# Twenty weight buffers, one scatter of whole rows per expert, the last down product as an ordinary block, and 8192-byte weight packets in a mixture-of-experts layer

## The chip, the cores and the metric

The kernel runs on one core of one Trainium2 chip. The metric is the device time of one execution in microseconds (us), lower is better; a kernel is judged by the median of its runs. The engines are named as in the profile: PE (TensorE matmuls), PEld (its weight loads), DVE (VectorE), ACT (ScalarE), POOL (GpSimd) and SP (SyncE), which here only issues DMAs. On-chip memory is SBUF, matmuls write to PSUM, and DRAM holds inputs, weights and outputs.

## What is computed

One trunk layer of a diffusion backbone on 512 latent and 128 context tokens of width 1024, all in float32. The first half (modulation, two attention mixers, output projection) is not touched by the change. The second half is a mixture of 16 experts in which each expert chooses its own tokens, 64 latent and 16 context rows, then a final norm:

```
aff = softmax(h @ w_router)                       # h = rms_norm(x)*(1+scale2)+shift2
gates, idx = top_k(aff.T, cap)                    # per expert: 64 latent, 16 context tokens
xe = h[idx]
a = xe @ w_gate[e];  u = xe @ w_up[e]             # 1024 x 1024 weights, f32, 16 experts
ye = (silu(a) * u) @ w_down[e] * gates
x  = x + gate2 * scatter_add(ye, idx)
y  = rms_norm(x, g_final)
```

## The kernel before

The part that matters is the expert stage, from about 605 us to the end. The three weight matrices of an expert (4 MB each) are read as four chunks of 1 MB, 192 chunks in all. SP issues them in the order of use (L710) into 16 SBUF buffers (`ESLOT`); they show in the trace as `early`, `late` and `raw`. A chunk holds 256 rows of a matrix, two for each of the 128 partitions: partition p has rows p and 128+p, so each partition's part is read as two packets of 4096 bytes. SP waits until PE has used the chunk that was in the buffer (`s_half`).

PE works by blocks of one matrix, 192 matmuls each (`expert_block`, L1196): g (gate), u (up) and d (down). The order is g0, u0, then for n = 1 to 15 the three blocks g(n), d(n-1), u(n), and at the very end d15, which stands apart as `side_product` (L1262) with matmuls of 512 columns. The 80 rows of an expert are three sets: 32 latent, 32 latent and 16 context rows in a set of 32. Each set stands in PSUM as four column quarters on four groups of 32 partitions, so one DVE operation on 128 x 256 handles a whole set, whose rows are spread over the four groups.

Per expert the other engines do this, each engine strictly in its written order:

- DVE: `output(n-1)` (L2127) multiplies the down product by gate and modulation into `y_q`, one operation per set; `tokens_turned(n+1)` (L2106, L2107) transposes the gathered rows `xg` into `xt` and copies the gates; `hidden(n)` (L2113, L2115) multiplies silu(gate) by up and transposes the result into `ht`.
- ACT: `silu(n)` (L1572); `scaled(n+1)` (L1563), 16 activations that turn `xt` into `xe`, which g(n+1) needs.
- POOL: `fetch` (L2337) gathers token rows from `x2_dram`; `scatter` (L2349) adds `y_q` into `x1_dram` with three indirect DMAs of 128 quarter rows (1 KB each).

So g(n+1) on PE cannot begin before the end of the chain d(n-1) on PE, `output(n-1)` and `tokens_turned(n+1)` on DVE, `scaled(n+1)` on ACT; the block u(n) runs on PE meanwhile.

Ahead of this stage, ACT writes the normalised tokens `xn_p` (L1543) and stores them to `x2_dram` (L1553) while weights already stream in; the first gathers read that store. At the end, SP reads the sums back as `x_f` (L722) after expert 14's scatter, ACT and DVE norm them (`finish`, L2150, L2152), expert 15's rows are added directly (`last_rows`) and POOL writes them out (L2376, L2378).

Of the kernel before, what the change touches and what calls it, by code (L numbers as in the profile page):

```python
# [51 lines left out]
ESLOT = 16  # L52
# [69 lines left out]
X1_STORED = 16 * (2 * NT + 1)  # L122
# [5 lines left out]
def chunk_of(kind, n):  # L128

    return {"g": 12 * n - 4, "d": 12 * n + 12, "u": 12 * n + 4}[kind]  # L130
# [98 lines left out]
def build(nc, x_prompt, x_sample, cache_attn_k, cache_attn_v, cache_diff_k, cache_diff_v, c, c_ctx,  # L229
# [5 lines left out]
    with ctx:  # L235
# [11 lines left out]
        scale2 = sb("scale2", [P, KD, 2])  # L247
        vec_t = sb("vec_t", [P, 81])
# [12 lines left out]
        gate_z = sb("gate_z", [P, 1])  # L261
        rows = sb("rows", [P, SETS, NE], U32)
        rows_z = sb("rows_z", [P, 1], U32)
        rows_c = sb("rows_c", [P, 1], U32)
        ss_l = sb("ss_l", [P, 4])
# [3 lines left out]
        def at(name, offset, shape, dt=F32):  # L269
            size = 4  # L270
            for n in shape[1:]:
# [60 lines left out]
        gate2 = at("gate2", 61440, [P, D])  # L332
# [39 lines left out]
                                                                 32768, 40960, 49152))]  # L372
# [3 lines left out]
        y_q = at("y_q", 2048, [P, 2, SETS, 256])  # L376
        bias_q = at("bias_q", 61440, [P, 256])
        y_z = at("y_z", 2048, [P, D])
# [7 lines left out]
        x1_dram = nc.dram_tensor("x1_dram", [TOK + CAPC, D], F32).ap()  # L386

        x1_quarters = x1_dram.rearrange("t (g n) -> (t g) n", g=4)
        x2_dram = nc.dram_tensor("x2_dram", [TOK + CAPC, 4, QROW], F32).ap()
        x2_quarters = x2_dram.rearrange("t g n -> (t g) n")  # L390
        g2_dram = nc.dram_tensor("g2_dram", [2, D], F32).ap()

# [6 lines left out]
        s_tab = sem("s_tab"); s_tab2 = sem("s_tab2"); s_vec = sem("s_vec"); s_x = [sem(f"s_tokens{t}") for t in range(NT)]  # L399
# [5 lines left out]
        s_silu = sem("s_silu"); s_vect = sem("s_vect"); s_ct = sem("s_ct"); s_xta = sem("s_xta"); s_xtd = sem("s_xtd")  # L405
        s_row = sem("s_row"); s_post = sem("s_post"); s_mod = sem("s_mod"); s_scale = sem("s_scale")
        s_lamw = sem("s_lamw"); s_lame = sem("s_lame"); 
# [18 lines left out]
        s_lgt = sem("s_lgt"); s_rt = sem("s_rt"); s_x2e = sem("s_x2e"); s_x2d = sem("s_x2d"); s_sub = sem("s_sub")  # L426
        s_sexp = sem("s_sexp"); s_affn = sem("s_affn"); s_afft = sem("s_afft"); s_affc = sem("s_affc")
        s_rowf = sem("s_rowf"); s_rowt = sem("s_rowt")
        s_quarter = sem("s_quarter"); s_affp = sem("s_affp"); s_x2out = sem("s_x2out"); s_g2 = sem("s_g2")
# [169 lines left out]
        def groups(eng, body):  # L599

            body(0, True, False)
            with eng.Fori(1, NG - 1) as i:
                body(i, False, False)
            body(NG - 1, False, True)

        def blocks(i, first):

            for e in range(EG):
                yield "g", e, 0 if first and e == 0 else chunk_of("g", e)
                if e or not first:  # L610
                    yield "d", e - 1, chunk_of("d", e - 1)
                yield "u", e, chunk_of("u", e)

        def done(i, kind, e):

            if kind == "g" and e == 0 and isinstance(i, int) and i == 0:
                return DENSE_HALVES + 4
            return DENSE_HALVES + i * GC + chunk_of(kind, e) + 4

        @block.sync  # L620
        def _(sp):
# [58 lines left out]
            def weights(i, kind, e, c0, first):  # L680
                for q in range(4):
                    c = c0 + q
                    if first and c == 2:
# [3 lines left out]
                    if first and c == 9:  # L687
# [3 lines left out]
                        sp.dma_start(x1_dram[TOK:TOK + CAPC, :], x_r[0:CAPC, 0, :]).then_inc(s_x1out, 16)  # L691
                    if not first or c >= ESLOT:
                        sp.wait_ge(s_half, i * GC + DENSE_HALVES + c - ESLOT + 1)
# [16 lines left out]
                    sp.dma_start(expert_chunk(c), expert_rows(i * EG + e, kind, q)).then_inc(s_slot[c % ESLOT], 16)  # L710

            def body(i, first):
                for kind, e, c0 in blocks(i, first):
                    weights(i, kind, e, c0, first)

            body(0, True)
            with sp.Fori(1, NG) as i:
                body(i, False)
            weights(NG, "d", -1, chunk_of("g", 0), False)
            sp.wait_ge(s_scat, 48 * (NE - 1))  # L720
# [8 lines left out]
        def expert_raw(c, i):  # L729
            return 16 * ((GC // ESLOT) * i + c // ESLOT + 1)  # L730

        @block.tensor
        def _(pe):
# [121 lines left out]
            pe.wait_ge(s_silu, 1)  # L855
            pe.transpose(bank(5, 0, 81), vec[:, :], ident[0:81, 0:81]).then_inc(s_vect, 1)
            pe.wait_ge(s_ct, 1)
# [309 lines left out]
            pe.wait_ge(s_affn, 1)  # L1167
            for t in range(NT):
                mm = pe.transpose(ps[0:NE, 512 + t * P:512 + (t + 1) * P], aff_n[:, t, 0:NE], ident)
            mm.then_inc(s_afft, 1)  # L1170
# [28 lines left out]
            def spread_columns(w, q):  # L1199

                return w.rearrange("p (j q a) -> p j q a", q=4, a=32)[:, :, q, :]
# [4 lines left out]
            def expert_block(i, kind, e, c0, first):  # L1206
                if kind == "g":
                    if e or not first:
                        pe.wait_ge(s_silu2, i * EG + e)
                        pe.wait_ge(s_xe, i * EG * KD + e * KD)  # L1210
                    else:
                        pe.wait_ge(s_affc, 1)
                elif kind == "u":
                    if e or not first:
                        pe.wait_ge(s_hm, i * EG + e)
                    else:
                        pe.wait_ge(s_rows, 5)
                else:
                    pe.wait_ge(s_ht2, i * EG + e + 1)
                    if first and e == 0:  # L1220
                        pe.wait_ge(s_gate2, 1)
                    else:
                        pe.wait_ge(s_yg, i * SETS * EG + SETS * e)
                if first and (kind, e) == ("g", 0):
                    for v in range(SETS):
                        for k in range(KD):
                            c = c0 + k // 2
                            pe.wait_ge(s_slot[c % ESLOT], expert_raw(c, i))
                            pe.wait_ge(s_xe0, v * KD + k + 1)
                            mm = set_product(bank(v, 0, 256), xe[:, 0, v], expert_chunk(c)[:, k % 2, :], spread_columns, k)  # L1230
                            if v == SETS - 1 and k % 2 == 1:
                                mm.then_inc(s_half, 1)
                    return
                for k in range(KD):
                    c = c0 + k // 2
                    if k % 2 == 0:
                        pe.wait_ge(s_slot[c % ESLOT], expert_raw(c, i))
                    w = expert_chunk(c)[:, k % 2, :]
                    if kind == "d":
                        set_product(bank(6, 0, 256), ht2[:, 0], w, quarter_columns, k)  # L1240
# [1171 lines left out]
```

## Time and profile before

| what | value |
|---|---|
| median of 3 runs | 1182.05 us (1178.09 to 1182.22) |
| profiled execution | 1175.39 us |
| its span (first to last instruction) | 1173.6 us |
| mean granted clock of PE | 0.986 |
| PE busy | 1104.6 us (94%) |
| DVE busy | 449.3 us (38%) |
| ACT busy | 367.7 us (31%) |
| POOL busy | 200.1 us (17%) |
| DMA traffic | 303.46 MB, 253 GB/s over the span |

The page gives the busy time of each engine, the chain of work that ended last and groups of equal instructions by line. A timeline row gives the start, the length, the instructions (xN for N in a row that are shown as one) and, in brackets, how long the engine had been idle before and what ended that idle time. PE's matmuls are recorded with modelled ends, so its pace is best read from the starts of blocks. The chain of waits names at each time the work that the end depended on.

### The profile page before, as it was taken

What the parts mean: (1) busy time and instruction counts of PE and PEld (TensorE: products, weight loads), DVE (VectorE), ACT (ScalarE), POOL (GpSimd) and SP (SyncE); (2) the same over time, 40 slices, a digit from 0 to 9 for tenths busy, and PEclk for the clock granted to TensorE, in tenths of its full rate; (3) what the DMA queues carried; (4) which work ended last, traced back from release to release, by engine and by line L of the source; (5) the groups of instructions that cost most, each with busy time, mean ns of one, the idle gap of its engine ahead of it and who ended that gap; (6) DMA issues with size and microseconds to landing.
All of it is one profiled execution on the core that took longest, in us unless ns stands there. A gap on an engine that the chain in (4) does not pass through costs nothing.

```text
span 1173.6 us, 28123 instructions
## 1 busy us (share of the span) xinstructions
PE 1104.6 (94%) x12399; PEld 797.6 (68%) x12399; DVE 449.3 (38%) x755; ACT 367.7 (31%) x818; POOL 200.1 (17%) x237
## 2 busy tenths in 40 slices
PE   6999999999999999999979999999999998999883
PEld 4679877778876777777857777777777555555540
DVE  4574458889957142244373110111111110101113
ACT  4333337777743212112244012222221121012103
POOL 1343450000000000010014022222222221121210
PEclk9999999999999999999997999999999999999997
DMA  9952242111052434549398999999999999999985
GB/s 365 305 199 72 73 94 47 31 35 34 9 221 69 153 137 144 179 155 358 126 367 312 411 395 397 395 395 396 396 396 395 396 399 411 398 385 397 379 319 196
DMA packets 117016, 303.46 MB, mean 259 GB/s; under 512 B 27817, under 2 KB 34818, under 8 KB 116386
## 3 DMA queue, kind: packets, MB, share of 16 engines
q1 hardware_dynamic: 104256, 273.21, 61.3%
q0 software_dynamic: 11472, 20.99, 6.9%
q10 hardware_dynamic: 1170, 7.48, 1.5%
q8 instruction: 98, 1.61, 0.5%
q14 instruction: 20, 0.16, 0.0%
HBM read 276.78 MB, written 19.64 MB: 253 GB/s over the span
## 4 chain that ended last, share of the span: by engine, by line
PE 71%; DMA 16%; DVE 5%; ACT 3%; issue 2%; SPq 2%; ACTq 0%; POOL 0%; DVEq 0%; POOLq 0%
PE ps L1196 29%; DMA late<-in_w_exp_down_dram 10%; PE ps L765 9%; PE ps L766 9%; PE ps L767 9%; PE ps L991 3%; PE ps L975 2%; DVE neg_max L1810 2%; SPq L710 2%; DMA raw<-in_w_exp_down_dram 2%; PE ps L1014 1%; DMA x_dram<-xn_p 1%; PE ps L1010 1%; DVE q_lo_t L1802 1%; DMA raw<-in_w_in_dram 1%
## 5 line engine op out<-in xcount | busy, mean ns | idle before, releaser
L1196 PE MATMUL ps<-late,xe 128*32 128x256 f32 x3648 | 200.3, 379 | 1.0 <-DMA late<-in_w_exp_gate_dram 1.0
L1196 PEld LDWEIGHTS ps<-late,xe 128*32 128x32 f32 x3648 | 133.6, 110 | 64.7 <-DMA late<-in_w_exp_gate_dram 2.9
L1563 ACT ACTIVATE xe<-xt,mod_t,scale 128x64 f32<-128x64 f32 x240 | 78.0, 413 | 184.8 <-DVE gates L2107 184.8
L2127 DVE SCALAR_TENSOR_TENSOR y_q<-ps,gates,gate_q 128x256 f32<-128x256 f32 x45 | 19.0, 478 | 303.2 <-PE ps L1196 303.2
L2349 POOL DMA_INDIRECT x_dram<-y_q,rows x45 | 71.4, 1587 | 373.6 <-DVE y_q L2127 364.4
L765 PE MATMUL ps<-w_hi,ht 128*128 128x512 f32 (+1 forms) x320 | 124.8, 390 | 0.0
L766 PE MATMUL ps<-raw_lo,ht 128*128 128x512 f32 (+1 forms) x320 | 121.8, 381 | 0.0
L767 PE MATMUL ps<-w_hi,ht 128*128 128x512 f32 (+1 forms) x320 | 121.8, 381 | 0.0
L1196 PE MATMUL ps<-late,ht 128*32 128x256 f32 x1920 | 109.4, 380 | 9.0 <-DMA late<-in_w_exp_down_dram 8.9
L1196 PEld LDWEIGHTS ps<-late,ht 128*32 128x32 f32 x1920 | 68.3, 110 | 47.4 <-DMA late<-in_w_exp_down_dram 14.8
L1196 PE MATMUL ps<-raw,xe 128*32 128x256 f32 x1632 | 92.2, 381 | 3.4 <-DMA raw<-in_w_exp_gate_dram 3.4
L527 DVE TENSOR_TENSOR raw_lo<-raw,w_hi 128x1024 fp32r<-128x1024 f32 x48 | 57.7, 1225 | 80.4 <-ACT w_hi L522 79.7
L522 ACT ACTIVATE w_hi<-raw 128x1024 fp32r<-128x1024 f32 x48 | 48.8, 1052 | 117.8 <-DMA raw<-in_w_in_dram 68.3
L1196 PEld LDWEIGHTS ps<-raw,xe 128*32 128x32 f32 x1632 | 59.9, 111 | 33.3 <-DMA raw<-in_w_exp_gate_dram 5.2
L1572 ACT ACTIVATE h_t<-ps 128x768 f32<-128x768 f32 x16 | 13.0, 811 | 204.2 <-PE ps L1196 204.2
L765 PEld LDWEIGHTS ps<-w_hi,ht 128*128 128x128 f32 x320 | 60.2, 188 | 16.4 <-issue 5.2
L767 PEld LDWEIGHTS ps<-w_hi,ht 128*128 128x128 f32 x320 | 60.1, 188 | 12.7
L766 PEld LDWEIGHTS ps<-raw_lo,ht 128*128 128x128 f32 x320 | 60.2, 188 | 11.2
L2113 DVE TENSOR_TENSOR h_t<-h_t,ps 128x768 f32<-128x768 f32 x16 | 15.3, 955 | 132.2 <-PE ps L1196 132.2
L1810 DVE TENSOR_REDUCE neg_max<-ps 128x1 f32<-128x768 f32 x64 | 58.2, 951 | 2.5 <-PE ps L975 2.3
L2299 POOL DMA_DIRECT2D gate<-in_b_mod_dram x2 | 1.1, 549 | 331.1 <-PE ps L767 331.1
L2337 POOL DMA_INDIRECT xg<-x_dram,rows x48 | 46.8, 976 | 39.6 <-DMA x_dram<-xn_p 21.3
(308 smaller groups left out, 1687.1 us busy)
## 6 DMA issues: line engine op xcount, KB each, us to landing
late<-in_w_exp_down_dram SPq DMA_DIRECT2D x44, 1024.0 KB, 21.0
late<-in_w_exp_up_dram SPq DMA_DIRECT2D x40, 1024.0 KB, 18.4
late<-in_w_exp_gate_dram SPq DMA_DIRECT2D x36, 1024.0 KB, 18.8
raw<-in_w_exp_gate_dram SPq DMA_DIRECT2D x18, 1024.0 KB, 18.8
raw<-in_w_in_dram SPq DMA_DIRECT2D x16, 1024.0 KB, 5.7
raw<-in_w_exp_up_dram SPq DMA_DIRECT2D x16, 1024.0 KB, 18.4
raw<-in_w_exp_down_dram SPq DMA_DIRECT2D x14, 1024.0 KB, 21.2
raw<-in_w_mod_dram SPq DMA_DIRECT2D x12, 1024.0 KB, 6.9
```

What stands on the lines that cost most here:

```text
L522: act.activation(w_hi[:, n % NHL, :], raw_half(raw, h), ACT.Copy).then_inc(s_hi, 1)
L527: dve.tensor_tensor(raw_half(raw_lo, h), raw_half(raw, h), w_hi[:, n % NHL, :].bitcast(F32), ALU.subtract)\
L710: sp.dma_start(expert_chunk(c), expert_rows(i * EG + e, kind, q)).then_inc(s_slot[c % ESLOT], 16)
L765: pe.matmul(b, stat_hi(k, tt), hi[:, kk, :], start=first, stop=False)
L766: pe.matmul(b, stat_hi(k, tt), lo[:, kk, :], start=False, stop=False)
L767: mm = pe.matmul(b, stat_lo(k, tt), hi[:, kk, :], start=False, stop=last)
L991: mm = pe.transpose(bank(4 + n % 3, b * P, (b + 1) * P), prob_row(2 * i + x // per)[:, kt * P:(kt + 1) * P], ident)
L1196: mm = pe.matmul(out[32 * q:32 * q + 32, :], x[:, k, :], columns_of(w, q), start=(k == 0), stop=(k == KD - 1))
L1563: a = act.activation(xe[:, e % 2, sets, k, :], xt[:, sets, k, :], ACT.Identity, scale=scale2[:, k, v:v + 1], bias=mod_t[:, 24 + k, v:v + 1])
L1810: dve.tensor_reduce(nm, src[:, :, 0:384], AX.XY, ALU.max, negate=True).then_inc(s_max, 1)
L2337: pool.indirect_dma_start(xg[:, n % 2, v, :], None, x2_quarters[:, :], bass.IndirectOffsetOnAxis(ap=rows[:, v, n:n + 1], axis=0))\
L2349: pool.indirect_dma_start(x1_quarters[:, :], bass.IndirectOffsetOnAxis(ap=rows[:, v, n:n + 1], axis=0), y_q[:, n % 2, v, :], None, compute ...
```

## The change

- `ESLOT` goes from 16 to 20: four more `late` buffers. Chunk 16 and chunk 19, the first users of two of the new places, wait for earlier users of that memory (`s_x2out`, `s_rows`, `s_post`, `s_ss2`).
- A chunk's partition p now holds the neighbouring rows 2p and 2p+1, read as one packet of 8192 bytes. The contraction order changes with it: `spread_columns` hands out columns in groups of 64, `xn_p` is written by ten strided activations instead of five, silu and multiply read their PSUM operand with a stride of two (`pairs_of`), and the modulation vectors are re-ordered once through DRAM into `mods_q` (three small DMAs on POOL, behind the scaling of the router's weights).
- `output` writes whole rows: `y_row` holds 80 rows of 1024, filled by 12 DVE operations of 32 (or 16) partitions x 256, each reading one partition group of PSUM and writing one column quarter. The scatter is one indirect DMA of 80 rows of 4 KB instead of three of 128 rows of 1 KB.
- silu, multiply and transpose are done set by set (three instructions for one), and a d block runs set by set (sets 0, 2, 1), each waiting for its own `ht`.
- The blocks end with u14, d14, g15, u15, d15; d15 is an ordinary block. Its last set is finished in four column quarters (`output_piece`, `last_sums`), with four squares on ACT. DVE does `finish(0)` and `finish(1)` ahead of `activations(15)`.
- The loops are written out, some semaphores are merged, and the final `gate2` through DRAM, `gate_z`, `y_z` and the store of dummy rows go.

```diff
-ESLOT = 16
+ESLOT = 20
+for _n in range(1, NE - 1):
+    EXPERT_BLOCKS += [("g", _n), ("d", _n - 1), ("u", _n)]
+EXPERT_BLOCKS += [("d", NE - 2), ("g", NE - 1), ("u", NE - 1), ("d", NE - 1)]
...
-            return w[0, n, 2 * q * P:(2 * q + 2) * P, :].rearrange("(k p) n -> p k n", p=P)
+            return w[0, n, 2 * q * P:(2 * q + 2) * P, :].rearrange("(p k) n -> p k n", p=P)
...
-                act.activation(xn_p[:, t, :, 0:256].rearrange("p q (k a) -> p q k a", a=32),
-                               x_r[:, t, :].rearrange("p (k q a) -> p q k a", q=4, a=32), ACT.Identity, scale=rs[:, t:t + 1])\
-                   .then_inc(s_xf, 1)
+                for j in range(2):
+                    a = act.activation(xn_p[:, t, :, 0:256].rearrange("p q (c j a) -> p q c j a", j=2, a=32)[:, :, :, j, :],
+                                       x_r[:, t, :].rearrange("p (c q a j) -> p q c a j", q=4, a=32, j=2)[:, :, :, :, j],
+                                       ACT.Identity, scale=rs[:, t:t + 1])
+                a.then_inc(s_xf, 1)
...
+            def output_piece(n, v, q):
+                count = 32 if v < 2 else CAPC
+                src = slice(32 * q, 32 * q + count)
+                b, o = (v, 0) if n == NE - 1 else (6 + v // 2, 256 * (v % 2))
+                return dve.scalar_tensor_tensor(y_row[n % 2][32 * v:32 * v + count, 256 * q:256 * q + 256],
+                                                bank(b, o, o + 256, src), gates[src, n % EG, v:v + 1],
+                                                gate2_q[src, v // 2, :], ALU.mult, ALU.mult)
...
                 for v in range(SETS):
-                    dve.scalar_tensor_tensor(y_q[:, e % 2, v, :], bank(6 + v // 2, 256 * (v % 2), 256 * (v % 2) + 256),
-                                             gates[:, e % EG, v:v + 1], gate2_q[:, v // 2, :], ALU.mult, ALU.mult)\
-                       .then_inc(s_yg, 1)
+                    for q in range(4):
+                        y = output_piece(n, v, q)
+                y.then_inc(s_yg, 1)
...
+            output(NE - 2)
...
+            finish(0)
+            finish(1)
+            activations(NE - 1)
+            for t in range(2, NT):
+                finish(t)
...
-                for v in range(SETS):
-                    pool.indirect_dma_start(x1_quarters[:, :], bass.IndirectOffsetOnAxis(ap=rows[:, v, n:n + 1], axis=0),
-                                            y_q[:, n % 2, v, :], None, compute_op=ALU.add).then_inc(s_scat, 16)
+                pool.indirect_dma_start(x1_dram[:, :], bass.IndirectOffsetOnAxis(ap=rows_t[0:EROWS, n:n + 1], axis=0),
+                                        y_row[n % 2][0:EROWS, :], None, compute_op=ALU.add).then_inc(s_scat, 16)
```

The order of DVE's instructions for one expert (`output`, `tokens_turned`, then the hidden activations), before:

```order
L2127 SCALAR_TENSOR_TENSOR y_q<-ps,gates,gate_q 128x256 x3
L2106 STREAM_TRANSPOSE xt<-xg 128x256 x3
L2107 COPY gates<-xg 128x3
L2113 TENSOR_TENSOR h_t<-h_t,ps 128x768
L2115 STREAM_TRANSPOSE ht_148<-h_t 128x768
```

The same place on DVE in the changed kernel:

```order
L2088 SCALAR_TENSOR_TENSOR y_row_154<-ps,gates,gate_q 32x256 x8
L2088 SCALAR_TENSOR_TENSOR y_row_154<-ps,gates,gate_q 16x256 x4
L2071 STREAM_TRANSPOSE xt<-xg 128x256 x3
L2072 COPY gates<-xg 128x3
L2079 TENSOR_TENSOR h_t<-h_t,ps 128x256
L2081 STREAM_TRANSPOSE ht_151<-h_t 128x256
```

Twelve instructions now stand ahead of the transposes where there were three; the last two rows follow three times.

The last blocks on PE before: the end of g15, then d14, u15 and the separate d15 (L1262):

```order
L1196 MATMUL ps<-raw,xe 32x256 x48
L1196 MATMUL ps<-raw,ht_148 32x256 x32
L1196 MATMUL ps<-late_137,ht_148 32x256 x16
L1196 MATMUL ps<-late_138,ht_148 32x256 x16
L1196 MATMUL ps<-raw,ht_148 32x256 x16
L1196 MATMUL ps<-late_137,ht_148 32x256 x8
L1196 MATMUL ps<-late_138,ht_148 32x256 x8
L1196 MATMUL ps<-late_139,xe 32x256 x24
L1196 MATMUL ps<-late_140,xe 32x256 x24
L1196 MATMUL ps<-late_141,xe 32x256 x24
L1196 MATMUL ps<-late_142,xe 32x256 x24
L1262 MATMUL ps<-late_143,ht_148 32x512 x12
```

The same place on PE in the changed kernel: the last set of d14, then g15, u15 and the first set of d15:

```order
L1182 MATMUL ps<-late_146,ht_151 32x256 x8
L1182 MATMUL ps<-late_147,ht_151 32x256 x8
L1182 MATMUL ps<-late_148,ht_151 32x256 x8
L1182 MATMUL ps<-late_149,ht_151 32x256 x8
L1182 MATMUL ps<-early_134,xe 32x256 x24
L1182 MATMUL ps<-early_135,xe 32x256 x24
L1182 MATMUL ps<-raw,xe 32x256 x96
L1182 MATMUL ps<-late_136,xe 32x256 x24
L1182 MATMUL ps<-late_137,xe 32x256 x24
L1182 MATMUL ps<-late_138,ht_151 32x256 x8
L1182 MATMUL ps<-late_139,ht_151 32x256 x8
L1182 MATMUL ps<-late_140,ht_151 32x256 x8
```

d14 moved ahead of g15, so that two whole blocks lie between it and d15.

## Rows read from the trace of the kernel before

**Rows 1.** The page: the chain that ended last, shares of the span by engine.

```profile
PE 71%; DMA 16%; DVE 5%; ACT 3%; issue 2%; SPq 2%; ACTq 0%; POOL 0%; DVEq 0%; POOLq 0%
```

**Rows 2.** The chain of waits, expert stage: start us, length us, what.

```profile
605.25 15.18 DMA x_dram<-xn_p
620.72 5.64 DMA xg<-x_dram,rows
627.41 264.10 PE ps L1196 x4858
891.51 23.54 DMA late<-in_w_exp_down_dram
...
1095.14 27.15 DMA late<-in_w_exp_down_dram
...
1133.19 8.89 DMA x_dram<-y_q,rows
...
1163.57 0.30 POOL out_dram L2376
```

**Rows 3.** Timeline of PE alone: start, length, what, [idle before, releaser]. Four stretches.

```profile
670.54 5.39 PE L1196 MATMUL ps<-early,xe 128*32 128x256 f32 x96
...
985.05 1.93 PE L1196 MATMUL ps<-late,ht 128*32 128x256 f32 x32 [1.68 <-DMA late<-in_w_exp_down_dram]
...
1127.54 10.54 PE L1196 MATMUL ps<-late,xe 128*32 128x256 f32 x192
1140.17 5.31 PE L1262 MATMUL ps<-late,ht 128*32 128x512 f32 x24 [2.09 <-DVE ht L2115]
```

**Rows 4.** Timeline of one expert, 784 to 808 us: block d, then u with its chain.

```profile
784.50 10.57 PE L1196 MATMUL ps<-late,ht 128*32 128x256 f32 x192
...
794.86 5.39 PE L1196 MATMUL ps<-early,xe 128*32 128x256 f32 x96
795.21 1.27 DVE L2127 SCALAR_TENSOR_TENSOR y_q<-ps,gates,gate_q 128x256 f32<-128x256 f32 x3 [18.75 <-PE ps L1196]
796.40 1.09 DVE L2106 STREAM_TRANSPOSE xt<-xg 128x256 f32<-128x256 f32 x3
...
797.96 5.20 ACT L1563 ACTIVATE xe<-xt,mod_t,scale 128x64 f32<-128x64 f32 x16 [12.30 <-DVE gates L2107]
```

**Rows 5.** The page, costliest groups: the output's instruction, busy us, mean ns.

```profile
L2127 DVE SCALAR_TENSOR_TENSOR y_q<-ps,gates,gate_q 128x256 f32<-128x256 f32 x45 | 19.0, 478 | 303.2 <-PE ps L1196 303.2
```

**Rows 6.** Timeline of DVE, 1126 to 1174 us: copies on partition groups, `finish(1)`, an 80-row product.

```profile
1128.97 0.48 DVE L2141 COPY gate_z<-gates 32x1 f32<-32x1 f32 x3
...
1150.45 1.28 DVE L2152 SCALAR_TENSOR_TENSOR x_f<-x_f,rs,g_fin 128x1024 f32<-128x1024 f32 x1
...
1154.47 0.74 DVE L2166 SCALAR_TENSOR_TENSOR y_z<-ps,gate_z,gate 80x512 f32<-80x512 f32 x1
```

**Rows 7.** Line L2141 alone: durations ns, least, median, most.

```profile
L2141 DVE COPY gate_z<-gates x3: 131/145/145, 1129.0 to 1129.3; 32x1 f32<-32x1 f32 x2, 16x1 f32<-16x1 f32 x1
```

**Rows 8.** DMA queues, 646 to 664 us: packets, MB, share of 16 engines.

```profile
q1 hardware_dynamic: 1885, 7.27, 100.8%
```

**Rows 9.** DMA queues, 56.8 to 67.2 us: the store of `ht`, 17920-byte packets.

```profile
q10 hardware_dynamic: 272, 4.59, 106.2%
```

**Rows 10.** DMA queues, 606 to 618 us: the store to `x2_dram` beside weights.

```profile
q10 hardware_dynamic: 655, 2.57, 52.0%
q1 hardware_dynamic: 651, 2.48, 50.3%
```

**Rows 11.** Stretches: us, length, busy (count) of PE, PEld, DVE, ACT, POOL, granted clock, DMA, GB/s.

```profile
981.50:986.50 5.00, 3.32 (x60) 1.81 (x64) 0.00 (x0) 0.00 (x0) 0.00 (x0) 1.00 1.03 414
628.20:631.60 3.40, 3.40 (x40) 2.18 (x35) 0.15 (x3) 3.40 (x12) 2.59 (x3) 0.50 0.65 211
1140.20:1143.60 3.40, 3.40 (x14) 0.75 (x17) 0.00 (x0) 0.00 (x0) 0.96 (x1) 0.50 0.62 205
```

**Rows 12.** Timeline of PE, first product of the stage: start, length, [idle before, releaser].

```profile
627.41 2.10 PE L1196 MATMUL ps<-early,xe 128*32 128x256 f32 x24 [2.12 <-ACT xe L1583]
```

More of the change, by code:

```diff
@@ L596, in expert_rows, with done @@
             w = {"g": w_exp_gate, "u": w_exp_up, "d": w_exp_down}[kind]
-            return w[0, n, 2 * q * P:(2 * q + 2) * P, :].rearrange("(k p) n -> p k n", p=P)
[L599 to L618, printed above, removed]
+            return w[0, n, 2 * q * P:(2 * q + 2) * P, :].rearrange("(p k) n -> p k n", p=P)
+        def done(kind, n):
+            return DENSE_HALVES + FIRST_CHUNK[kind, n] + 4
         @block.sync
@@ L678, in _ @@
                         sp.dma_start(x_n[:, t, :], xs[t] if t < NTL else x_prompt[0]).then_inc(s_x[t], 16)
-            def weights(i, kind, e, c0, first):
+            for kind, n in EXPERT_BLOCKS:
                 for q in range(4):
-                    c = c0 + q
-                    if first and c == 2:
+                    c = FIRST_CHUNK[kind, n] + q
+                    if c == 2:
                         for t in range(NT):
@@ L686, in weights @@
                             sp.dma_start(x1_dram[t * P:(t + 1) * P, 0:NW], x_r[:, t, 0:NW]).then_inc(s_x1out, 16)
[L687 removed]
+                    if c == 9:
                         for t in range(NT):
@@ L709, in weights @@
                         sp.wait_ge(s_x1out, X1_STORED)
[L710 to L720, printed above, removed]
+                    elif c == 16:
+                        sp.wait_ge(s_x2out, 16 * (NT + 1))
+                        sp.wait_ge(s_rows, 5)
+                    elif c == 19:
+                        sp.wait_ge(s_post, MODS_DONE + 1)
+                        sp.wait_ge(s_ss2, 2 * NT)
+                    sp.dma_start(expert_chunk(c), expert_rows(n, kind, q)).then_inc(s_slot[c % ESLOT], 16)
+            sp.wait_ge(s_scat, 16 * (NE - 1))
             for t in range(NT):
@@ L1224, in expert_block @@
-                if first and (kind, e) == ("g", 0):
-                    for v in range(SETS):
+                elif n == 0:
+                    pe.wait_ge(s_gate2, 1)
+                else:
+                    pe.wait_ge(s_yg, n)
+                if kind == "d":
+                    last = n == NE - 1
+                    for at_set, v in enumerate((0, 2, 1)):
+                        pe.wait_ge(s_ht2, SETS * n + at_set + 1)
+                        out = bank(v, 0, 256) if last else bank(7, 0, 256) if v == 2 else bank(6, 256 * v, 256 * v + 256)
@@ L1232, in expert_block @@
+                            mm = set_product(out, ht2[:, v], expert_chunk(c)[:, k % 2, :], quarter_columns, k)
+                            if at_set == 2 and k % 2 == 1 and not last:
                                 mm.then_inc(s_half, 1)
+                        if last:
+                            mm.then_inc(s_front, 1)
                     return
@@ new lines, in activations @@
+            def activations(n):
+                dve.wait_ge(s_half, done("u", n))
+                dve.wait_ge(s_silu2, n + 1)
+                for at_set, v in enumerate((0, 2, 1)):
+                    dve.tensor_tensor(paired_of(h_t[:, v, :]), paired_of(h_t[:, v, :]), pairs_of(bank(3 + v, 0, 256)), ALU.mult).then_inc(s_dve, 1)
+                    dve.wait_ge(s_dve, own())
+                    t = dve.transpose(ht2[:, v, :, :].rearrange("p k b -> p (k b)"), h_t[:, v, :]).then_inc(s_ht2, 1)
+                dve.sem_inc(s_hm, 1)
@@ L2131, in body @@
-            def body(i, first, last):
-                for e in range(EG):
-                    if e or not first:
-                        output(i, e - 1)
-                    if not last or e < EG - 1:
-                        tokens_turned(i, e + 1)
-                    else:
-                        dve.wait_ge(s_xgt, NE)
-                        for v in range(SETS):
-                            own_rows = slice(32 * v, 32 * v + (32 if v < 2 else CAPC))
-                            dve.tensor_copy(gate_z[own_rows, :], gates[own_rows, EG - 1, v:v + 1]).then_inc(s_rows, 1)
-                    hidden(i, e)
+                    for q in range(4):
+                        y = output_piece(n, v, q)
@@ L2145, in finish @@
+                y.then_inc(s_yg, 1)
+            for n in range(NE - 1):
+                if n:
+                    output(n - 1)
+                tokens_turned(n + 1)
+                activations(n)
+            output(NE - 2)
             def finish(t):
```

331 lines of the change are left out of this document (142 added, 189 removed).

## The prediction

> **What bounds the kernel now.** I read the chain of waits first, then the timeline of one expert, then the DMA queues. By the page the last chain lies 71% on PE and 16% on DMA [rows 1]. In the expert stage it lies on PE alone from 627.41 for 264 us, and from 891.51 on it keeps returning to weights on their way [rows 2]: the stage is first bound by PE, later by the weight stream. How much the waits cost is read from starts of blocks. A block without waits takes 794.86 - 784.50 = 10.36 us [rows 4]. From the start of u1 to that of u15, 670.54 to 1127.54 [rows 3], lie 42 blocks, 435.1 us at that pace; 457.0 passed. So **21.9 us** are waits for weights, nearly all behind 891.51. Over those last 236 us an expert took 31.08 x 236 / 214.1 = 34.25 us, which is the stream's pace; PE's is 31.08.
>
> The second thing to see is the slack of the chain beside block u [rows 4]. u5 starts at 794.86. DVE forms the output in three operations from 795.21, starts the transposes at 796.40, and ACT's `xe` ends at 797.96 + 5.20 = 803.16, 8.30 us behind the block's start. g6 can begin at 10.36. The slack is **2.06 us**, and it is what the twelve output pieces will spend.
>
> **The change part by part.**
>
> *Twenty buffers, larger packets: -21.9 us.* Sixteen buffers put off the waits for 264 us, a lead of 264 / 31.08 x (34.25 - 31.08) = 27 us; four more add four chunks of about 2.6 us (7.27 MB in 18 us [rows 8]), so 37. Packets of 17920 bytes went at 4.59 MB in 10.4 us, 441 GB/s [rows 9], those of 4096 at 404; 8192 lies between. By rate a straight line through the two packet times (162 and 650 ns) gives 307 ns against 324; by the shares in the same rows (100.8 and 106.2%) about 320. An expert's 12 chunks so gain 0.4 to 1.7 us, and the stream's pace is 32.5 to 33.8. Even with PE at 31.08 the lead would last about all 14.5 experts; with the slower PE below it does. I take all 21.9 away; at the slower pace some 5 could stay if PE didn't slow down.
>
> *Twelve output pieces: +37.2 us.* A piece works on 32 or 16 partitions, but has 256 elements a partition as before. The length of a row sets the price, not the partitions: 80 x 512 took 0.74 us, 128 x 256 0.478 [rows 5, 6]. So a piece is taken at 478 ns. What counts is the distance between starts. Three `y_q` in a row, all on the same partitions, took 1.27 us [rows 4], so they overlap: (1270 - 478) / 2 = 396 ns from start to start. The three copies to `gate_z`, each on another group of 32 partitions as the pieces are, did not: they took 0.48 us for 131 + 145 + 145 = 421 ns of work [rows 6, 7], so each began 30 ns behind the end of the one before. I take the pieces by the row that is like them, 478 + 30 = 508 ns: 12 make 6.10 us where the transposes waited 1.19. `xe` then ends 8.30 + 4.91 = 13.21 us behind the start of u, and PE stands **2.86 us** before g. This holds for g2 to g14, 13 times: g1 has no output ahead of it, and before g15 now lies d14. 13 x 2.86 = 37.2. At 396 ns it would be 1.50 each, 19.5 together.
>
> The Trainium skill, "VectorE: DVE Perf Modes", section "Two Vector instructions with no wait between them", says that an instruction whose inputs or output start in another group of 32 partitions than those of the last one starts only when all earlier Vector instructions have finished. The trace agrees with it in the `gate_z` copies [rows 7]; by that rule all pieces stand apart, by the row of `y_q` alone they would overlap, and the stall would be 1.50.
>
> *The clock: +13.6 us.* Behind 1.68 us of idle PE at 983 the granted clock stayed 1.00 (2.4 GHz) [rows 3, 11]. Behind 2.09 and 2.12 us [rows 3, 12] it stood at 0.50 (1.2 GHz) for the 3.40 us shown, though PE was busy in all of them [rows 11]. Half of 3.4 is 1.7 us lost. A stall of 2.86 us is longer than both. If every one did it, 13 x 1.7 = 22; if none, 0. The nearest rows are those that dropped, but only two are there and I don't know how it depends on the work around; I take 8 of 13.
>
> *The store of the tokens: +5.0 us.* The first gather waits for the store of `xn_p`, 605.25 to 620.43 [rows 2]. Between 606 and 618 the store and the weights had 655 and 651 packets [rows 10]: one in turn, whatever their size, 0.32 us a pair on each of 16 engines. The store has 656 rows of 4352 bytes, 41 an engine. If each shares its turn with a weight packet that takes 307 to 324 ns instead of 162, that is 41 x 0.145 to 0.162, about 6.3 us later. The gather (5.64 us) may get some back; unseen, I take 1.3. Bounds 3 and 7.5 (the ten strided activations may take longer than five).
>
> *The end: -2.6 us.* From the start of u15 to POOL's last store took 1163.57 - 1127.54 = 36.03 us [rows 2, 3]; it holds u15, 2.09 us of idle PE, then the slow d15, then norms that waited for the scatter of expert 14, 8.89 us [rows 2]. Now d14 lies before g15, so that scatter has two blocks (20.7 us) to run in. The new end: u15 10.36, first set of multiply and transpose 1.25 (a good half of the 2.09 for three sets), d15 10.36, then quarters, norm and issue, an estimate of 8.2 (7 to 10) from the same steps of before: 30.2. But `finish(0)` and `finish(1)` stand ahead of `activations(15)` on DVE, and d15 waits behind them. `finish(1)` ended at 1151.73 [rows 6], 9.65 us behind the landing of the scatter (1142.08 [rows 2]). From d14's end: output 6.8, issue 1.6, landing X, then 9.65, against 20.72; with X = 8.89 d15 comes 6.2 late, with 4 us 1.3. One DMA of 80 packets where three had 384: I take 2.0. So 32.2, -3.85. And u14 is now followed at once by d14, with nothing over its multiply and transpose: +1.25.
>
> *At nothing:* silu and multiply in three parts (they have block g or d over them except at the end), `mods_q` (long before its first use), one scatter for three on POOL, which no one on the path waits for until the end, set order in d, merged semaphores. Were the cover of the hidden activations gone, each d would wait about 1 us; block g, 10.36 us, covers some 2.5.
>
> **Sum:** -21.9 + 37.2 + 13.6 + 5.0 - 3.85 + 1.25 = +31.3 us. On the profiled execution, 1175.39 us (span 1173.6), that is 1206.7. The median of the three runs is 1182.05, so I state 1182.05 + 31.3 = **1213.3**. Its own range: no drops of the clock 1199.7, all 13 1221.7, with the store and the end at their bounds 1197 to 1226.
>
> **The rivals.**
>
> *The pieces overlap* like the three `y_q`. For: same operation, no waits between. Against: the `gate_z` copies. Stalls 13 x 1.50 = 19.5, shorter than 1.68, so no drops: -21.9 + 19.5 + 5.0 - 2.6 = 0, **1182**, within 1175 to 1188.
>
> *Faster, since the pieces are covered.* If a piece on 32 partitions took under 0.27 us, twelve would end inside 1.19 + 2.06 = 3.25 us and PE would never wait before g. That is the point from which it decides. Then -21.9 + 5.0 - 2.6 = -19.5, **1162.5**. Against: the 80-row product, which is no shorter for its fewer rows.
>
> *The end goes wrong:* X = 8.89 or more, and d15 waits over 6 us behind the two `finish`, with a drop of the clock: +6, **1219**. For: the order on DVE. Against: a quarter of the packets.
>
> *The packets don't change:* the DMA still moves 4096 bytes at a time. Then the store isn't late and the stream stays at 34.25, a little slower than PE at 33.9: -5, **1208**.
>
> **How the numbers follow.** The forecast 0.65, the end 0.09, packets unchanged 0.02, overlap 0.17, faster 0.07. The first three are all slower. A measurement of this kernel tells about 0.5% (6 us) from no change; of the overlap's 0.17, 0.10 lies within that and 0.035 on each side. So faster 0.11, same 0.10, slower 0.79. The range runs from 1180 to 1226: above, all drops and a late end; below, it takes in over half of the overlap and leaves out the faster case and the rest.
>
> **What would show it.** In the profile after: twelve pieces in a row taking about 6.1 us (4.8 if they overlap) between d and the transposes; PE idle before g2 to g14, about 2.9 us, ended by ACT's `xe`; starts of u blocks 34 to 36 us apart; no DMA waits on PE behind g2; granted clock 0.50 behind some of the idle times and a mean below 0.986; 8192-byte packets; the `x2_dram` store landing some 6 us later; d15 starting 1 to 4 us behind u15. I am wrong if the pieces follow at under 400 ns, if the stalls are there but DMA waits stay as well, or if the start of g0 is as early as before.

## The result

The changed kernel is slower: 1205.1 us in the median of 4 runs (1202.93 to 1208.3) against 1180.07 us, a ratio of 1.0211 (95% interval 1.0193 to 1.0229). The medians lie 25.0 us apart, the two profiled executions 32.9 (1208.3 and 1175.39); the terms below are read from those two and must make 32.8, the difference of the spans (1206.4 and 1173.6). The two differences lie 8 us apart because the profiled execution of the kernel before is 4.7 us under its median and that of the changed kernel 3.2 us over its own; which terms hold these 8 us isn't shown.

The page of the changed kernel: the chain's shares by engine, the weight queue (packets, MB, share), and the group of the output pieces.

```profile
q1 hardware_dynamic: 79648, 273.15, 59.7%
...
PE 82%; DVE 5%; issue 5%; DMA 3%; ACT 3%; ACTq 0%; POOL 0%; DVEq 0%; POOLq 0%
...
L2088 DVE SCALAR_TENSOR_TENSOR y_row<-ps,gates,gate_q 32x256 f32<-32x256 f32 (+1 forms) x192 | 92.2, 480 | 288.1 <-PE ps L1182 285.4
```

Beside [rows 1], DMA's share of the chain fell from 16% to 3%: the waits for weights are gone. What took their place stands in the chain of waits of the changed kernel (start, length, what):

```profile
605.86 21.65 DMA x_dram<-xn_p
...
627.78 2.95 DMA xg<-x_dram,rows
...
694.14 32.97 PE ps L1182 x576
727.12 2.23 issue
729.35 31.29 PE ps L1182 x576
760.64 2.24 issue
762.87 32.93 PE ps L1182 x576
...
1137.02 31.29 PE ps L1182 x576
1168.31 5.10 issue
1173.41 13.47 PE ps L1182 x192
...
1194.35 0.31 POOL out_dram L2340
```

Beside [rows 2]: three blocks of PE, then an idle stretch of 2.23 us, thirteen times. "issue" there means that the releaser isn't named; the timeline of one expert shows what ends just before g starts (the answer to [rows 4]):

```profile
818.76 5.39 PE L1182 MATMUL ps<-raw,xe 128*32 128x256 f32 x96
819.03 5.92 DVE L2088 SCALAR_TENSOR_TENSOR y_row<-ps,gates,gate_q 32x256 f32<-32x256 f32 x12 [18.79 <-PE ps L1182]
...
824.98 1.10 DVE L2071 STREAM_TRANSPOSE xt<-xg 128x256 f32<-128x256 f32 x3
...
826.26 5.20 ACT L1532 ACTIVATE xe<-xt,mods_q 128x64 f32<-128x64 f32 x16 [16.66 <-issue]
...
831.56 3.66 PE L1182 MATMUL ps<-late,xe 128*32 128x256 f32 x64 [2.23 <-issue]
```

The twelve pieces take 5.92 us, `xe` ends at 831.46, and g starts 0.10 us later, 12.80 us behind the start of u instead of 10.36. Behind some of these idle stretches the clock fell (length, busy time and count of PE, PEld, DVE, ACT, POOL, granted clock, DMA share, GB/s):

```profile
829.40:831.50 2.10, 0.00 (x0) 0.00 (x0) 0.20 (x1) 2.06 (x7) 0.95 (x1) 1.00 1.01 302
831.56:835.00 3.44, 3.44 (x64) 2.51 (x68) 2.11 (x6) 0.00 (x0) 0.00 (x0) 1.00 1.03 362
...
865.07:868.47 3.40, 3.40 (x36) 2.21 (x40) 2.17 (x6) 0.00 (x0) 0.00 (x0) 0.53 1.02 364
```

Of the thirteen stretches of three blocks, five took 32.9 us instead of 31.29 (694, 763, 865, 967 and 1036 us), each behind an idle stretch no longer than the others'. The sum: waits for weights -21.9; thirteen starts of g later by 2.44, +31.7; five half-clock stretches of 1.68, +8.4; first product 631.85 against 627.41 [rows 12], +4.4; from there to u1 (680.95, against 670.54 [rows 3]) another +6.0; u14 to d14 +1.3; from the start of u15 to POOL's store 36.6 us against 36.03, +0.6; from there to the last landing +2.0. Together +32.5 of the 32.8.

### The profile page after: what moved, and what is told of

Its sections match the earlier page's. It is cut to its first block, busy times and chain, and to the rows that moved or that the text cites. A ratio compares the mean times of both kernels' runs of the same rounds, so it can differ in the third digit from the quotient of the medians.

```text
span 1206.4 us, 28125 instructions
## 1 busy us (share of the span) xinstructions
PE 1110.1 (92%) x12495; PEld 825.9 (68%) x12495; DVE 527.9 (44%) x963; ACT 371.4 (31%) x860; POOL 148.9 (12%) x204
## 4 chain that ended last, share of the span: by engine, by line
PE 82%; DVE 5%; issue 5%; DMA 3%; ACT 3%; ACTq 0%; POOL 0%; DVEq 0%; POOLq 0%
PE ps L1182 43%; PE ps L751 9%; PE ps L753 9%; PE ps L752 9%; PE ps L977 2%; PE ps L961 2%; DMA x_dram<-xn_p 2%; DVE neg_max L1775 2%; PE ps L1000 1%; PE ps L996 1%; DVE q_lo_t L1767 1%; DMA raw<-in_w_in_dram 1%; PE ps L773 1%; PE ps L882 1%; PE ps L848 1%
## 5 line engine op out<-in xcount | busy, mean ns | idle before, releaser
L1182 PE MATMUL ps<-late,xe 128*32 128x256 f32 x3936 | 219.5, 381 | 15.6 <-issue 15.6
L2088 DVE SCALAR_TENSOR_TENSOR y_row<-ps,gates,gate_q 32x256 f32<-32x256 f32 (+1 forms) x192 | 92.2, 480 | 288.1 <-PE ps L1182 285.4
L1182 PEld LDWEIGHTS ps<-late,xe 128*32 128x32 f32 x3936 | 153.7, 111 | 77.9 <-issue 20.0
L1532 ACT ACTIVATE xe<-xt,mods_q 128x64 f32<-128x64 f32 x240 | 78.0, 414 | 233.5 <-issue 150.2
L1182 PE MATMUL ps<-late,ht 128*32 128x256 f32 x2400 | 136.8, 385 | 6.2 <-issue 6.2
L1182 PEld LDWEIGHTS ps<-late,ht 128*32 128x32 f32 x2400 | 93.3, 112 | 45.8 <-issue 9.9
L2321 POOL DMA_INDIRECT x_dram<-y_row,rows_t x15 | 21.9, 1457 | 440.8 <-DVE y_row L2088 440.8
L1182 PE MATMUL ps<-early,xe 128*32 128x256 f32 x768 | 51.9, 421 | 14.4 <-ACT xe L1549 7.3
L2079 DVE TENSOR_TENSOR h_t<-h_t,ps 128x256 f32<-128x256 f32 x48 | 19.0, 395 | 84.8 <-remote 61.0
L1182 PEld LDWEIGHTS ps<-early,xe 128*32 128x32 f32 x768 | 33.1, 121 | 30.8 <-issue 22.0
## 6 DMA issues: line engine op xcount, KB each, us to landing
late<-in_w_exp_down_dram SPq DMA_DIRECT2D x50, 1024.0 KB, 13.6
```

The costliest lines, as they stand in the source:

```text
L1182: mm = pe.matmul(out[32 * q:32 * q + 32, :], x[:, k, :], columns_of(w, q), start=(k == 0), stop=(k == KD - 1))
L1532: a = act.activation(xe[:, n % 2, sets, k, :], xt[:, sets, k, :], ACT.Identity, scale=mods_q[:, k, v:v + 1], bias=mods_q[:, k, 2 + v:3 + v])
L2088: return dve.scalar_tensor_tensor(y_row[n % 2][32 * v:32 * v + count, 256 * q:256 * q + 256], bank(b, o, o + 256, src), gates[src, n % EG, ...
L2321: pool.indirect_dma_start(x1_dram[:, :], bass.IndirectOffsetOnAxis(ap=rows_t[0:EROWS, n:n + 1], axis=0), y_row[n % 2][0:EROWS, :], None, c ...
```

## Experiments

Each is measured against the kernel before on the same chip (its median was 1179.0 to 1180.3 us), and compared with the changed kernel's 1205.1. **Theory A** is that of the prediction: DVE's pieces, each held until the one before has ended, stand in the chain from d to g. Rivals are a limit in the weight stream or in the order of PE's own instructions (B), and that the pieces' distance is their own length (C).

**Turning first.** The one edit, on DVE:

```diff
-                if n:
-                    output(n - 1)
                 tokens_turned(n + 1)
+                if n:
+                    output(n - 1)
                 activations(n)
```

> The changed kernel with one edit: on DVE the turning of the next expert's rows (tokens_turned) stands ahead of the twelve output pieces instead of behind them. Theory A (the pieces, standing in the chain from block d to the next block g, are what holds PE up): the idle times of 2.23 us before g2 to g14 and the half-clock stretches behind five of them go, 13 x 2.44 + 5 x 1.68 = 40 us less than the changed kernel, about 1165 us, and PE takes 31.1 us an expert unless weights are late. Rival B (PE is held by the weight stream or by the way the kernel is written out): the idle times stay or weight waits of the same size take their place, within 8 us of the changed kernel.

Measured: 1176.06 us (10 runs), ratio 0.9967 (0.9949 to 0.9984): 29 us less than the changed kernel and a little faster than the kernel before. The 2.23-us stretches are gone, so A's mechanism holds and B falls; but 29 isn't 40. PE took 32.2 us an expert, not 31.1. PE's weight loads show why (start, length, [idle before]):

```profile
786.01 2.32 PEld L1182 LDWEIGHTS ps<-late,xe 128*32 128x32 f32 x42
788.67 0.17 PEld L1182 LDWEIGHTS ps<-late,xe 128*32 128x32 f32 x6 [0.34 <-issue]
789.41 0.16 PEld L1182 LDWEIGHTS ps<-late,xe 128*32 128x32 f32 x5 [0.57 <-issue]
790.13 1.91 PEld L1182 LDWEIGHTS ps<-late,xe 128*32 128x32 f32 x39 [0.57 <-issue]
```

Once an expert PE issues in bursts of a few loads every 0.73 us for some 2 us, at the full clock and with no semaphore named, at the time when POOL issues its third gather (788.53 us). In the changed kernel that gather is issued at 829.53 us, inside the idle stretch before g (829.33 to 831.56), which would cover such bursts.

**One partition group.** The same pieces, all reading group 0:

```diff
-                src = slice(32 * q, 32 * q + count)
+                src = slice(32 * q, 32 * q + count) if n == NE - 1 else slice(0, count)
```

> The changed kernel, but for experts 0 to 14 all twelve pieces read the first group of 32 partitions (PSUM, gates and modulation), so three quarters of the output are wrong values; number, size and order of the instructions are the same. Theory A (a piece that reads another partition group than the one before starts only when that one has ended): nine of eleven distances fall from 494 to about 396 ns, twelve pieces take 5.0 us instead of 5.92, the idle time before g falls from 2.23 to about 1.3 us, and with it the half-clock stretches go: 13 x 0.9 + 8 = 20 us less, about 1185 us. Rival C (494 ns is simply what such an operation takes on 32 partitions): pieces stay at 5.92 us, idle at 2.23, no change of the time.

Measured: 1181.42 us, 24 us less than the changed kernel. The timeline of DVE:

```profile
809.33 4.97 DVE L2088 SCALAR_TENSOR_TENSOR y_row<-ps,gates,gate_q 32x256 f32<-32x256 f32 x12 [18.25 <-PE ps L1182]
```

Twelve pieces take 4.97 us instead of 5.92, with nothing changed but the group that nine of them read. A piece itself still lasts 466 ns (median; 478 in the changed kernel), so it is the distance that shrank. So the group is what holds a piece, and C falls. The half-clock stretches went too: all stretches between the shorter stalls took the same time, 32.6 us an expert.

**4096-byte packets.** Each chunk in two DMAs, one a row:

```diff
-                    sp.dma_start(expert_chunk(c), expert_rows(n, kind, q)).then_inc(s_slot[c % ESLOT], 16)
+                    for k in range(2):
+                        sp.dma_start(expert_chunk(c)[:, k:k + 1, :], expert_rows(n, kind, q)[:, k:k + 1, :]).then_inc(s_slot[c % ESLOT], 16)
...
-            return 16 * (c // ESLOT + 1)
+            return 32 * (c // ESLOT + 1)
```

> The changed kernel, but each chunk of weights is moved by two DMAs, one for each of the two rows of a partition, so in packets of 4096 bytes again; memory contents and all products are the same. Theory A: the store of the tokens shares its turns with small packets again and lands some 6 us earlier behind its issue (15 us instead of 21.7), the first gather takes longer again, so the first product starts about 4.4 us earlier; the rest stays, since PE is the slower one: 4 to 5 us less than the changed kernel, about 1200.5 us. Rival (the larger packets cost nothing at the start): the same time as the changed kernel. If the larger packets are worth something in the stream, weight waits on PE appear and it is slower.

Measured: 1201.98 us, 3.1 less than the changed kernel, though the runs of the two overlap (up to 1203.97 here, from 1202.93 there); the rows say more. The chain of waits:

```profile
606.21 15.48 DMA x_dram<-xn_p
621.97 5.85 DMA xg<-x_dram,rows
...
628.94 5.88 PE ps L1183 x55
```

The store takes 15.48 us again instead of 21.65, and the gather 5.85 instead of 2.95; the first product comes 2.9 us earlier. So the delay of the first product is the packets' doing, and no weight waits came back.

**Sixteen buffers.**

```diff
-ESLOT = 20
+ESLOT = 16
```

> The changed kernel with 16 weight buffers instead of 20. Theory A (with PE at 33.5 us an expert or more the stream keeps up without the four): no weight waits or a few, 0 to 4 us slower than the changed kernel. Rival (the four buffers are what removed the waits): waits as before from about 890 us on, up to 20 us slower, about 1225 us.

Measured: 1207.22 us, 2 us more, again with overlapping runs, and PE's chain has the same 2.23-us stretches and no weight waits. In this kernel the four buffers are worth at most 2 us.

**Expert 15's activations ahead of the norms.**

```diff
-            finish(0)
-            finish(1)
             activations(NE - 1)
-            for t in range(2, NT):
+            for t in range(NT):
```

> The changed kernel, but on DVE expert 15's activations stand ahead of finish(0) and finish(1). Theory A (d15 starts late because DVE does the two final norms first): the 5.10 us of idle PE before d15 become about 1.1, as between u14 and d14, and the half-clock stretch behind it (d15 took 13.5 us instead of 10.4) goes: 4 to 7 us less than the changed kernel, about 1199 us. Rival (d15 waits for something else, or the norms that come later then end last): no change.

Measured: 1203.64 us, 1.5 less, which is within the spread of the runs. d15 in the timeline of PE, and one of DVE's norms in the chain of waits:

```profile
1168.32 10.57 PE L1182 MATMUL ps<-late,ht 128*32 128x256 f32 x192 [1.06 <-issue]
```

```profile
1174.05 1.28 DVE x_f L2120
```

The idle time is 1.06 us and the clock stays up, as theory A expected, and the profiled execution is 6.2 us shorter; the median gained only 1.5. Two things stand against a larger gain. The rival is partly right too: the norms now come behind the activations on DVE and end last. d15 ends at 1178.89, but DVE, busy without a pause, starts on its last set only at 1180.73, where in the changed kernel it started 0.03 us behind PE. And the changed kernel's 5.10 us were a long case: in the eight other runs with the same code at this place the waits were 1.65 to 2.89 us five times and 4.30, 5.09 and 8.67 us in the other three.

**Weights behind the token store.**

```diff
+                    if c == 10:
+                        sp.wait_ge(s_x2out, 16 * (NT + 1))
                     if c >= ESLOT:
```

> The changed kernel, but SP holds weight chunk 10 and those behind it until the store of the tokens has landed. Theory A (the store lands late because it takes turns with weight packets): the store lands within about 10 us of its issue instead of 21.7, the first product starts at about 624 instead of 631.9 (the rows are then found by DVE at about 623), 7 to 8 us less than the changed kernel, about 1197 us; the chunks still come before their blocks. Rival (the first gather is bound by something else): the same start, or weight waits before the third block.

Measured: 1196.97 us, 8.1 less. First product and its wait:

```profile
625.18 1.93 PE L1184 MATMUL ps<-early,xe 128*32 128x256 f32 x32 [0.60 <-ACT xe L1551]
```

The start comes 6.7 us earlier; the last chain ahead of it is now DVE's search for the rows, not the store, and no weights come late.

**The bursts.** Three runs on top of "turning first". In the first, POOL gathers one expert ahead (`fetch(3)` before the loop, `fetch(n + 4)` in it), in the second experts 4 to 15 aren't gathered at all:

```diff
             fetch(2)
+            fetch(3)
             for n in range(NE - 1):
-                if n + 3 < NE:
-                    fetch(n + 3)
+                if n + 4 < NE:
+                    fetch(n + 4)
                 scatter(n)
```

```diff
-                dve.wait_ge(s_xgd[b], 48 * ((n + 1) // 2))
+                dve.wait_ge(s_xgd[b], 48 * ((min(n, 2 + b) + 1) // 2))
...
-                if n + 3 < NE:
+                if n + 3 < 4:
                     fetch(n + 3)
```

> Turning first, as in the run before, and on POOL each gather moved ahead by one expert, so that its packets no longer follow the scatter's. In the run with the turning first PE took 32.2 us an expert instead of 31.1: it issued in bursts for about 2 us at the end of each block u, just when the scatter's and the gather's packets began to move. Theory D (that burst stretch comes from the indirect transfers of POOL): it moves or splits, with part of it at the time of the gathers; if it needs both at once it goes, about 1160 us. Rival E (it belongs to that place in PE's own instructions): it stays at the end of block u and 32.2 us an expert, 1176 us.

> Turning first, but the rows of experts 4 to 15 are not gathered (their products use old rows, so the output is wrong); scatters and all else stay. Theory D (the burst stretch at the end of block u comes with POOL's gathers): it goes from expert 2 or 3 on, PE takes 31.1 us an expert, 14 us less than with the gathers, about 1162 us. Rival E (it belongs to the scatter's packets or to PE's own place): 32.2 us an expert, 1176 us.

Measured: 1181.33 us and 1163.92 us. With the early gathers, scatter and gathers lie 8 us apart, and the bursts moved into block g, to where the gathers are. POOL and PE's loads there:

```profile
787.62 1.47 POOL L2321 DMA_INDIRECT x_dram<-y_row,rows_t  x1 [20.96 <-DVE y_row L2088]
795.56 0.99 POOL L2309 DMA_INDIRECT xg<-x_dram,rows  x1 [6.47 <-DVE gates L2072]
...
798.12 0.95 POOL L2309 DMA_INDIRECT xg<-x_dram,rows  x1 [0.30 <-issue]
```

```profile
793.97 4.55 PEld L1182 LDWEIGHTS ps<-late,xe 128*32 128x32 f32 x80
799.09 0.16 PEld L1182 LDWEIGHTS ps<-late,xe 128*32 128x32 f32 x5 [0.58 <-issue]
799.85 2.54 PEld L1182 LDWEIGHTS ps<-late,xe 128*32 128x32 f32 x50 [0.60 <-issue]
```

Without gathers PE runs from 654.84 to 1097.03 in one piece, 31.1 us an expert:

```profile
654.84 442.19 PE ps L1182 x8186
```

So the bursts come with POOL's gathers (theory D), not with the scatter and not from PE's place (E). It is the issue on POOL that they go with, not the gathers' packets: with the early gathers POOL's DMA queue moved no packet at all between 798.1 and 799.6 us, in the midst of the bursts. And without gathers the scatter's packets alone left PE's loads untouched (152 in 8.14 us from 783.91 on). By the medians the gathers cost 12 us (1176.06 against 1163.92). In the two profiles PE takes 12.6 us less from its first product to the end of u14 without them, and from POOL's store to the end of the span, behind PE's work, 2.5 us less. Why the early gathers made the kernel 5 us slower than the turning first alone isn't shown. Why gathers cause bursts here is open as well: in the kernel before, gathers of the same size ran beside PE at 802 to 806 us, and its loads went on (188 loads in 10.09 us):

```profile
800.04 10.09 PEld L1196 LDWEIGHTS ps<-raw,xe 128*32 128x32 f32 x188
```

The third run of this group has the turning first and 4096-byte packets:

> Turning first, and weights in 4096-byte packets (two DMAs a chunk). Theory A: the token store lands earlier (4 us gain, as when the packets alone were halved); the stream then needs about 34 us an expert against PE's 32.2, and twenty buffers carry that for most of the stage: 1172 us, with few or no weight waits. Theory D2 (the stretch in which PE issues in bursts comes from 8192-byte packets beside the gathers): PE goes at 31.1 us an expert and weight waits may appear behind it, about 1160 us. Rival (the larger packets are what feeds PE now): weight waits of some 15 us, 1185 us or more.

Measured: 1181.76 us, 32.2 us an expert on PE with the bursts at their old place and no weight waits. So the larger packets don't make the bursts (D2 falls). The time lies between the 1172 us of A and the 1185 of the rival: it is 5.7 us slower than with 8192 bytes, although its first product comes 2.9 us earlier. The larger part of the loss is before d15, which waited 8.67 us instead of 4.30.

**All three edits.** Turning first, activations first, weights behind the store; then the same with 4096-byte packets, and with 16 buffers:

> Three edits together: turning first on DVE, expert 15's activations ahead of the final norms, weights from chunk 10 on behind the token store. Theory A: the gains of the three add: about 1176 - 7.5 - 6 = 1162 us, with 32.2 us an expert on PE and no weight waits; faster than the kernel before by about 1.5%. Rival (with PE earlier the weight stream is too late): weight waits appear on PE before the last blocks, 1170 us or more.

> The three edits together (turning first, activations of expert 15 ahead of the norms, weights behind the token store) with 4096-byte packets. Theory A (packet size matters only where the stream is short): at 32.2 us an expert no or few weight waits, within 5 us of the same kernel with 8192-byte packets, 1169 us. If the larger packets cause the bursts: about 1155 us. Rival (the larger packets are needed): weight waits and 1178 us or more.

> The three edits together (turning first, activations of expert 15 ahead of the norms, weights behind the token store) with 16 weight buffers instead of 20. With PE at 32.2 us an expert the stream is the slower one in its stretches: it moves 408 GB/s there, some 13.7 MB an expert, 33.5 us. Theory A (the lead of the buffers carries the difference, 1.3 us x 14 = 18 us): 16 buffers hold about 10 us less than 20, so weight waits come back late in the stage, up to 10 us: 1170 to 1179 us. Rival (buffers no longer matter once the packets are larger): within 2 us of the same kernel with 20, 1169 us, and no weight waits.

| kernel | median us | ratio to before (95%) |
|---|---|---|
| all three | 1168.85 | 0.9908 (0.9883 to 0.9934) |
| with 4096-byte packets | 1176.48 | 0.9968 (0.9954 to 0.9982) |
| with 16 buffers | 1168.40 | 0.9906 (0.9883 to 0.9928) |

The three edits together beat both kernels, by 0.9% against the kernel before, but the gains don't add: 1162 us was expected. The first product comes 6.6 us earlier than with the turning first alone, about as expected; at the end DVE's norms end last, as they do in the run with the activations first. The packets matter here (7.6 us, where at most 5 were expected), the buffers don't; the expectation of up to 10 us of waits with 16 was wrong. The stretch from 700 to 800 us with 8192-byte and then with 4096-byte packets (last column GB/s):

```profile
700.00:800.00 100.00, 99.40 (x1791) 79.18 (x1786) 27.46 (x66) 19.27 (x61) 13.05 (x12) 1.00 1.02 408
```

```profile
700.00:800.00 100.00, 99.49 (x1799) 84.42 (x1793) 27.47 (x66) 18.17 (x58) 13.05 (x12) 1.00 1.03 398
```

The stream is full in both, at 408 and 398 GB/s. With the slower one PE waited 2.3 us for weights in all; the loss came at the end, where the last weights still held the DMA engines while the sums of expert 14 went out and came back (chain of waits, 4096-byte packets):

```profile
1118.27 8.88 DMA x_dram<-y_row,rows_t
1127.16 13.19 DMA x_f<-x_dram
```

## Why the prediction was right, and where it was off

The direction, the mechanism and the size were right: 1213.3 us was forecast within 1180 to 1226, 1205.1 was measured; +31.3 as a sum, +25.0 by the medians. That the profiles' +32.8 came so close to the sum is in part luck: the pieces and the clock were taken 10.7 us too high, the end and what wasn't foreseen 12.5 us too low. Point by point:

- **The waits for weights, -21.9:** gone in full. The reason that I gave was only in part the right one. The four buffers are not needed for it (2 us in the changed kernel, nothing in the best one); PE's slower pace of 33.5 us an expert is enough with either sixteen buffers or 4096-byte packets, each tried alone. The straight line through the packet times at two sizes promised up to 5.3% more, the shares 1.2%; 408 against 398 is 2.5%.
- **The pieces, +37.2:** the mechanism was shown twice, by taking it out of the chain and by reading one group. The size was 31.7: a piece follows at (5.92 - 0.48) / 11 = 495 ns, not 508, and from the transposes to the first `xe` it took 1.28 us instead of 1.56 (the copy of the gates 0.23 instead of 0.43). The row of the `gate_z` copies [rows 7] was the right one to take; the row of `y_q` would have given 19.5.
- **The Trainium skill,** "VectorE: DVE Perf Modes", section "Two Vector instructions with no wait between them": the trace agrees. Within a set the pieces have the same output group and only the groups that they read change, and they are held; with one group to read, twelve take 4.97 us instead of 5.92.
- **The clock, +13.6:** 8 of 13 were taken, 5 came, 8.4 us. All stalls have the same 2.23 us, so the length of the idle time alone doesn't decide it.
- **The store, +5.0:** +4.4, of which the store is +6.5 us (21.65 against 15.18 [rows 2]), the gather -2.7 and the later issue of the store +0.6. A pair of packets took 0.29 us on an engine by [rows 10] (16 x 12 us / 655), not the 0.32 of the prediction; in the changed kernel 421 rows of the store moved from 606 to 618 us, 0.46 us each. Halving the packets and moving the weights behind the store both confirm it.
- **The end, -2.6:** it was +1.9 in the profile (0.6 and 1.3). The step that failed is the landing X with what follows it. The scatter did land quickly, 3.9 us behind the end of its issue (1155.25; `x_f` was asked for at 1159.18). But the first tile of `x_f` reached ACT only at 1166.7, 7.5 us behind its issue, where it had been 4.0 before. d15 waited 5.10 us, where 3.25 were taken, and fell to the lower clock: 13.47 us, where it takes 10.6 at the full clock. No term had that; it is the rival "the end goes wrong" in a smaller size. The waits vary: with the same code at this place the first tile took 3.8 to 7.9 us in the other runs, and d15 waited 1.65 to 8.67. What sets them isn't shown.
- **Behind POOL's store (1194.35), at nothing:** +2.0 us. It is no accident: from that store to the end of the span it takes 12.0 to 12.1 us in the changed kernel and all its variants but one, 10.03 before, and 9.5 where experts 4 to 15 aren't gathered. The trace has POOL's closing drain there, 7.54, 5.50 and 4.97 us. Why it grew isn't shown.
- **Not foreseen:** the 6.0 us between the first product and u1. Most of it lies between 637 and 642 us, where PE ran 22 matmuls in 5 us (about 93 would go at its usual pace, an estimate from 192 in 10.36 us). It issues in the same bursts there, again beside gathers; that these cause it at that place was not tried apart.

The rival "the pieces overlap" (1182) is refuted by the distances; where the pieces were made to overlap, with one group, PE took 32.6 us an expert, 1.5 over its own pace, which is the stall that this rival counted. That the time, 1181.42, came so close to its price is in part luck, since it counted neither the 6.0 us ahead of u1 nor the end as it came. "The packets don't change" falls by the same stretch from 606 to 618 us: the weight queue moved 3.42 MB in 477 packets, where it had moved 2.48 MB in 651 [rows 10].

## What to carry to other kernels

Count the instructions that stand ahead of the hand-over on an in-order engine, and price small ones at their full length when neighbours work on different partition groups: three operations turned into twelve cost 4.8 us an expert here, 2.44 of it on the path, though DVE was busy only 44% of the time. Where such work isn't what the next step waits for, put the hand-over ahead of it; that one swap was worth 29 us. And before adding buffers against a wait for transfers, see which side is slower once the other edits are in.

## What was not expected of the hardware

- While POOL issued indirect gathers, PE issued in bursts: 1.1 us lost an expert, gone when the gathers were left out, and moved with them. The kernel before shows none beside the same gathers.
- Idle stretches of 2.23 us lowered the granted clock behind 5 of 13, about every third one; those of 1.04 to 1.06 before d14 did so in no run.
- Larger weight packets fed the stream 2.5% better (408 against 398 GB/s) and delayed another queue's store from 15.5 to 21.7 us. The two queues' packets stayed near each other in number: 655 and 651 between 606 and 618 us before [rows 10], 421 and 477 in the changed kernel.
